# Head norms of the 64-wide branches taken from PSUM, with the squares on ScalarE

## The edit

ScalarE no longer copies a query or key projection of `na` and `diff` to SBUF; it writes its squares to one of two scratch buffers. VectorE sums the squares and multiplies the projection, read from its PSUM bank, by the result of the power, into SBUF. The bank's next user waits for that multiply (`heads_normed`) where it waited for the copy (`proj_read`). ScalarE waits, before it overwrites a scratch buffer, for the norm of two tiles earlier; VectorE takes over the wait for the turned keys. The `mla` branch stays as it was.

```diff
@@ gemm_first (TensorE)
-                        banks[t] = k.bank_of[(*key, t)] = split_bank(k.proj_read, *key, t)
+                        banks[t] = k.bank_of[(*key, t)] = split_bank(k.heads_normed, *key, t)
@@ project (TensorE)
+                reader = k.heads_normed if branch != "mla" and part in "kq" else k.proj_read
                 gemm_split((branch, l, part), cols,
-                           [((branch, l, part, t), t, (k.proj_read, branch, l, part, t)) for t in tiles_of(l, kind)])
+                           [((branch, l, part, t), t, (reader, branch, l, part, t)) for t in tiles_of(l, kind)])
@@ project (ScalarE)
-                    dst, src = k.head_rows[:, t, 0:512], bank
-                    if part == "q" and t in tiles_of(l, "kv"):
-                        wait(k.turned, branch, l, "k", t, 1)
-                activate(dst, src, ACT.Copy).then_inc(k.proj_read.sem, k.proj_read.step(branch, l, part, t))
+                    if len(squared) >= 2:
+                        wait(k.heads_normed, *squared[-2])
+                    activate(k.head_squares[branch][:, len(squared) % 2, :], bank, ACT.Square).then_inc(k.proj_read.sem, k.proj_read.step(branch, l, part, t))
+                    squared.append((branch, l, part, t))
@@ head_norm (VectorE)
                 wait(k.proj_read, branch, l, part, t)
+                if part == "q" and t in tiles_of(l, "kv"):
+                    wait(k.turned, branch, l, "k", t, 1)
+                bank = k.bank_of[branch, l, part, t].rearrange("p (h d) -> p h d", h=8)
+                sq = k.head_squares[branch][:, squares[0] % 2, :].rearrange("p (h d) -> p h d", h=8)
+                squares[0] += 1
+                then(v.tensor_reduce(k.ss[:, 0:8], sq, X_AXIS, ALU.add))
+                rstd(k.ss[:, 0:8], dim, branch, l, part, t)
+                v.tensor_tensor(k.head_rows[:, t, 0:512].rearrange("p (h d) -> p h d", h=8), bank,
+                                k.ss[:, 0:8].unsqueeze(2).to_broadcast([P, 8, dim]), ALU.mult)\
+                    .then_inc(k.heads_normed.sem, k.heads_normed.step(branch, l, part, t))
+                wait(k.heads_normed, branch, l, part, t)
+                return
@@ build_program
+        k.head_squares = {"na": split(y_flat[:, 2048:3072], 2), "diff": split(pp[:, 0:1024], 2)}
```

More of the change, by code:

```diff
@@ L1053, in scalar_program @@
                 expert(2 * i + j, False)
+    squared = []
     for l in range(LAYERS):
@@ L1096, in project @@
                 bank = k.bank_of[branch, l, part, t]
[L1097 to L1102, removed]
-                else:
-                    dst, src = k.head_rows[:, t, 0:512], bank
-                    if part == "q" and t in tiles_of(l, "kv"):
-                        wait(k.turned, branch, l, "k", t, 1)
-                activate(dst, src, ACT.Copy).then_inc(k.proj_read.sem, k.proj_read.step(branch, l, part, t))
+                if part in ("v", "ckv", "cq"):
+                    dst, src = {"v": (k.v[:, t, :], bank), "ckv": (k.ckv_rows[:, t, :], bank[:, 0:288]),
+                                "cq": (k.cq_rows[:, t, :], bank[:, 0:384])}[part]
+                    activate(dst, src, ACT.Copy).then_inc(k.proj_read.sem, k.proj_read.step(branch, l, part, t))
+                else:
+                    if len(squared) >= 2:
+                        wait(k.heads_normed, *squared[-2])
+                    activate(k.head_squares[branch][:, len(squared) % 2, :], bank, ACT.Square).then_inc(k.proj_read.sem, k.proj_read.step(branch, l, part, t))
+                    squared.append((branch, l, part, t))
                 if (branch, part, t) == ("na", "k", 1):
@@ L1678, in vector_program @@
         xn_reader[t] = (("h", 0), 2 + t, 1)
+    squares = [0]
     all_rows = lambda t: k.ctx_rows[:, t, :] if t < 2 else k.x_rows[:, t - 2, :]
@@ L1702, in vector_program, with head_norm @@
                 h_low(l, t)
-        def head_norm(branch, part, t):
+        def head_norm(branch, part, t, squares=squares):
             dim = QK_DIM[branch]
```

## What the kernel has to compute

```python
def rms_norm_2(x, g):
    xf = x.astype(jnp.float32)
    y = xf * lax.rsqrt(jnp.mean(xf * xf, axis=-1, keepdims=True) + EPS)
    return (y * g.astype(jnp.float32)).astype(x.dtype)
...
    (na_q, na_k, na_v, cq, ckv, k_rope, dq, dk, dv, z, gm) = jnp.split(h @ w_in_l, split_points, axis=-1)
    na_q = rms_norm_2(na_q.reshape(lead + (NA_HEADS, HEAD_DIM)), na_q_g)
    na_k = rms_norm_2(na_k.reshape(lead + (NA_HEADS, HEAD_DIM)), na_k_g)
...
    dq = rms_norm_2(dq.reshape(lead + (DIFF_HEADS, 2, DIFF_D)), diff_q_g)
    dk = rms_norm_2(dk.reshape(lead + (DIFF_HEADS, 2, DIFF_D)), diff_k_g)
...
        d_q = apply_rope(d_q, cos_d, sin_d)
        d_k = apply_rope(d_k, cos_d, sin_d)
```

## The kernel as it stood

| What | Value |
|---|---|
| median of 3 runs | 2139.96 us (2139.28 to 2156.98) |
| the profiled execution's own time | 2140.98 us |
| its span in the trace | 2139.2 us |
| TensorE matmul busy | 1857.7 us (87%) |
| VectorE busy | 719.9 us (34%) |
| ScalarE busy | 555.9 us (26%) |
| GpSimd busy | 535.2 us (25%) |
| chain that ended last, by engine | PE 71%, DVE 10%, POOL 9%, issue 4%, ACT 4%, DMA 2% |

### Its profile

One profiled execution on the slowest core, in us unless ns is written; L12 is line 12 of the kernel. 1 busy time (PEld: TensorE's weight loads), 2 busy tenths in 40 slices (PEclk: granted clock), 3 DMA queues, 4 the chain that ended last, 5 costly groups with the idle time before them and its releaser, 6 DMA issues.

```text
span 2139.2 us, 21358 instructions
## 1 busy us (share of the span) xinstructions
PE 1857.7 (87%) x8370; PEld 1274.0 (60%) x8370; DVE 719.9 (34%) x1313; ACT 555.9 (26%) x975; POOL 535.2 (25%) x300
## 2 busy tenths in 40 slices
PE   7788988699996999997699999978789986799887
PEld 5575664434433876785477775654676673567554
DVE  3232121321215343115352433532553224334342
ACT  1210012000002245122261224412234422423422
POOL 0220000000005221133511451211351343355233
PEclk9899999799998999999799999989889997899899
DMA  7542310799994220122001234124313231033143
GB/s 288 195 157 79 131 66 0 294 394 393 396 394 122 92 66 15 57 80 81 20 23 65 71 104 153 60 79 117 108 59 99 71 122 39 20 118 107 51 140 106
DMA packets 142076, 269.20 MB, mean 126 GB/s; under 512 B 22688, under 2 KB 27040, under 8 KB 141984
## 3 DMA queue, kind: packets, MB, share of 16 engines
q1 hardware_dynamic: 141984, 267.92, 36.1%
HBM read 266.86 MB, written 1.05 MB: 125 GB/s over the span
## 4 chain that ended last, share of the span: by engine, by line
PE 71%; DVE 10%; POOL 9%; issue 4%; ACT 4%; DMA 2%; POOLq 0%; SPq 0%; DVEq 0%; ACTq 0%
PE bank L362 8%; PE bank L363 8%; PE bank L364 8%; PE bank L853 6%; PE bank L420 5%; PE bank L432 5%; PE bank L767 5%; PE bank L443 5%; PE bank L789 5%; PE bank L657 5%; PE bank L677 3%; POOL small L1874 3%; POOL probs L1950 2%; PE bank L632 2%; POOL split_ring L1905 1%
## 5 line engine op out<-in xcount | busy, mean ns | idle before, releaser
L1905 POOL TENSOR_TENSOR split_ring<-weights_qt_kt,split_ring 128x2048 fp32r<-128x2048 f32 (+2 forms) x56 | 245.7, 4393 | 677.1 <-ACT split_ring L887 677.1
L362 PE MATMUL bank<-split_ring,h_hi 128*128 128x512 f32 (+2 forms) x896 | 363.1, 405 | 23.9 <-DVE h_lo L1287 8.7
L363 PE MATMUL bank<-split_ring,h_hi 128*128 128x512 f32 (+2 forms) x896 | 346.4, 387 | 0.0
L364 PE MATMUL bank<-split_ring,h_lo 128*128 128x512 f32 (+2 forms) x896 | 346.2, 386 | 0.0
L1874 POOL TENSOR_TENSOR small<-small 128x8 f32<-128x8 f32 (+3 forms) x79 | 93.4, 1183 | 514.9 <-DVE small L1248 514.3
L362 PEld LDWEIGHTS bank<-split_ring,h_hi 128*128 128x128 f32 x896 | 172.2, 192 | 66.6 <-issue 13.8
L363 PEld LDWEIGHTS bank<-split_ring,h_hi 128*128 128x128 f32 x896 | 172.5, 192 | 38.3 <-issue 8.1
L364 PEld LDWEIGHTS bank<-split_ring,h_lo 128*128 128x128 f32 x896 | 171.9, 192 | 32.6
L887 ACT ACTIVATE split_ring<-weights_qt_kt 128x2048 fp32r<-128x2048 f32 (+2 forms) x76 | 140.1, 1848 | 119.0 <-DMA weights_qt_kt<-in_w_in 84.1
L432 PE MATMUL bank<-ht,weights_qt_kt 128*128 128x256 f32 x640 | 146.1, 392 | 5.0 <-DVE ht L1271 5.0
L443 PE MATMUL bank<-const,probs 128*128 128x128 f32 x608 | 106.3, 297 | 47.9 <-DVE y L1280 15.4
(11 more groups left out here) (215 smaller groups left out, 2237.1 us busy)
## 6 DMA issues: line engine op xcount, KB each, us to landing
weights_qt_kt<-in_w_in SPq DMA_DIRECT2D x60, 1024.0 KB, 5.1
weights_qt_kt<-in_w_gate_flat SPq DMA_DIRECT2D x16, 2048.0 KB, 14.3
weights_qt_kt<-in_w_up_flat SPq DMA_DIRECT2D x16, 2048.0 KB, 18.5
weights_qt_kt<-in_w_down_flat SPq DMA_DIRECT2D x16, 2048.0 KB, 17.3
weights_qt_kt<-in_w_ada SPq DMA_DIRECT2D x12, 2048.0 KB, 8.0
weights_qt_kt<-in_w_in SPq DMA_DIRECT2D x7, 2048.0 KB, 9.9
weights_qt_kt<-in_w_br SPq DMA_DIRECT2D x12, 1024.0 KB, 6.5
weights_qt_kt<-in_w_kv SPq DMA_DIRECT2D x4, 2048.0 KB, 8.1
```

What stands on the lines that cost most here:

```text
L362: nc.tensor.matmul(out, h_hi, w_hi[:, c, :], start=(kt == 0), stop=False)
L363: nc.tensor.matmul(out, h_hi, w_lo[:, c, :], start=False, stop=False)
L364: mm = nc.tensor.matmul(out, h_lo, w_hi[:, c, :], start=False, stop=(kt == KT_D - 1))
L1905: g.tensor_tensor(k.split_ring[:, slot, 0:n], k.pool6[:, slot * SLOT:slot * SLOT + n], k.split_ring[:, slot, HALF:HALF + n].bitcast(F32), ...
```

## Timing with the edit

The changed kernel takes 2194.7 us (median, 2192.61 to 2199.98) against 2140.54 us before: slower by 54 us, where 17 were forecast. The profiled execution spans 2192.9 us against 2139.2.

The account below looks back on a forecast made before the run. It took TensorE's matmuls to bound the neighbourhood branch and the head norms to bound the differential k. Terms 10 + 6 + 2 - 0.7 made +17 us, so 2157 us, range 2145 to 2165.

Parts of the forecast that it names:

- a hold of the banks: Projections in the na and differential branches: PSUM bank comes free at the norm's multiply, not the copy; +17 us in sum.
- A wait of 6 us for v's tile 3: Differential v: tile 3 needs the bank of k's tile 3, reached at 1228.4 but free near 1234.5; stands 6 us.
- z's tile 3, also put at 6 us: Differential gate projection, layer 0: z's tile 3 waits for q's tile 3 behind a rotary step, +6 us.
- a wait costs what it lasts: Whole sum: TensorE's waits entered as idle time alone, 10 + 6 + 2 us, with no term for a slower clock.
- the two k and v terms: Differential branch, both layers: q starts at 1253.3 instead of 1248.3 after v's wait, +5 us each, +10 together.
- A wait of 2 us: Neighbourhood branch, layer 0: the gate projection z waits about 2 us.
- The fourth's norm ends some 3 us sooner: Differential k: squaring off VectorE saves 0.70 us on each of two tiles, 1.71 on the third; fourth norm 3 us sooner.
- And so would k's heads: Differential k: the heads, bound by the head norms, would also end some 3 us sooner.
- its other outcome, 2133 us without any wait: Strongest opposite case: norms end before banks are wanted, leaving shorter norm chains, 3 + 3 + 0.7 us; no separate chance given.
- q of the last layer: Layer 1 has two q tiles and two other banks for z: no wait, -0.7 us.

## Looking back

### Why the prediction was wrong

It said slower, by 17 us, from a hold of the banks, and gave 0.76 to a change within 1%; measured are 54 us, over 2%. The direction and the wait that it named were right. Its sum priced a wait at its own length, left out the waits of the neighbourhood v, and had no term for the clock.

- **Main cause, as forecast in kind.** The PSUM bank of a query or key projection is held until the norm's multiply, and TensorE's next projection waits for it. With the squares kept on ScalarE, but a copy to SBUF put back and the bank freed by ScalarE again, the kernel took 2137.4 us against 2194.7, and TensorE's 23.5 us of waiting for the multiply were gone; with the hold put alone into the kernel before, it took 2186.2.
- **A wait of 6 us for v's tile 3, the fourth of the differential v.** Measured 5.1 us in either layer, for the cause that was named: GpSimd's rotary step of tile 2 stands ahead of tile 3's power. z's tile 3, also put at 6 us, waited 5.2 us.
- **The first step that failed: a wait costs what it lasts.** The sum booked idle time only. Behind each 5 us wait the granted clock was 0.50 and the matmuls came every 0.43 us and not every 0.23 until it rose again. The differential k and v took 8.5 us longer with 5.5 of waiting, q and z 9.4 with 6.0. With the turning, which gave back 1.3 us, the two k and v terms are 14.4 us and not 10, and z's is 9.4 and not 6. The Trainium skill, in TensorE: Matmul & The Clock Gate, "HAM oscillation — how this bites in real kernels", describes this: waits between bursts of matmuls let the clock fall, and the next burst starts at the low level. The trace agrees, with 0.43 against 0.23 us for each matmul.
- **The neighbourhood branch.** A wait of 2 us was forecast for its z in layer 0; it waited 1.8 us in two parts, and the stage took 2.7 us more with the clock at its full level, so a short wait too costs more than it lasts. For its v the sum had no term, and no reason was given. Its third and fourth tile waited 1.9 and 0.9 us in layer 0 and its third 1.9 us in layer 1, where the clock was then at half for 3.4 us; the stages took 3.5 and 3.8 us more. That is 7.3 us that the sum lacked.
- **The largest term that was missing: 23.4 us in a stage that the diff doesn't touch.** The neighbourhood attention of layer 0 took 97.2 us instead of 73.8, because for 51 us TensorE was granted 1.2 GHz while busy without a gap. It is not a wait and not new work, and the sum had nothing for it. With a few transposes ahead of it doubled and every wait kept, it took 73.8 us and the kernel 2176.9. With the hold put alone into the kernel before, TensorE waited 32.4 us for the multiply and not 23.5, and the attention took 73.8 us in the traced execution. With transposes doubled in the kernel before, and no wait added, seven of ten executions lost 21 to 32 us at a lower granted clock. So the new waits are neither enough for the fall nor needed for a loss of its size. The change brought it on in four of four executions by its times and clocks, most likely by shifting the attention's start; what makes a start fall or not stays open.
- **The gain.** "The fourth's norm ends some 3 us sooner" held: counted from the start of the differential k, it ended 3.2 us sooner in layer 0. "And so would k's heads" did not: q started only 1.3 us sooner behind v, since the turning of four tiles became the bound. The sum had booked it so; its other outcome, 2133 us without any wait, had counted 3.
- **Outside the sum, small.** The differential attention ran 4.7 us shorter in layer 0 and 2.2 longer in layer 1. In layer 0 the granted clock was 0.50 from 1300.2 to 1310.4 us in the kernel before and 1.00 throughout in the changed one.

Together: 14.4 + 9.4 + 2.7 + 7.3 + 23.4 - 1.3 (q of the last layer, forecast at 0.7) - 4.7 + 2.2 = 53.4 of the 53.7 us. Without the attention's half clock the forecast would still have been 13 us short, for what the waits cost beyond their length and the neighbourhood v.

### What to carry to other kernels

Reading a value from PSUM and not from a copy saves work for one engine, but it stretches the bank's life over everything between: here a sum, a power on another engine, and that engine's rotary step of the tile before. Count who waits for the bank next, with the slowest tile of the chain in order, before taking the copy away; 28 copies of 0.6 us on ScalarE, which was busy 26% of the time, kept 23.5 us of waiting off TensorE. And book a wait of TensorE with the slow matmuls behind it: here 5.5 us of standing in a stage cost 8.5.

### What the runs showed of the hardware that was not expected

TensorE can stay at the half clock for 51 us while the trace shows it busy throughout (20.00 of 20.00 us in two windows). Whether it does is not settled by the waits ahead; the start of the stage is what differed in the traces (782.4 to 784.0, 791.6 and 795.2 us without a fall, 788.3 and 788.4 with one). These are TensorE's first instructions of the attention, from the timeline, with the idle time ahead of each in brackets; first the kernel before, then the changed one:

```profile
783.69 1.13 PE L767 MATMUL bank<-weights_qt_kt 64*128 64x256 f32 x4 [0.72 <-ACT weights_qt_kt L887]
785.57 0.44 PE L443 MATMUL bank<-const,probs 128*128 128x128 f32 x2 [0.76 <-ACT probs L887]
785.94 0.70 PE L767 MATMUL bank<-weights_qt_kt 64*128 64x256 f32 x2
786.57 0.44 PE L443 MATMUL bank<-const,probs 128*128 128x128 f32 x2
```

```profile
788.33 1.13 PE L768 MATMUL bank<-weights_qt_kt 64*128 64x256 f32 x4 [0.72 <-ACT weights_qt_kt L888]
790.21 0.52 PE L443 MATMUL bank<-const,probs 128*128 128x128 f32 x2 [0.76 <-ACT probs L888]
790.66 1.22 PE L768 MATMUL bank<-weights_qt_kt 64*128 64x256 f32 x2
791.81 0.69 PE L443 MATMUL bank<-const,probs 128*128 128x128 f32 x2
```

The same matmuls with the same idle times of 0.72 and 0.76 us; in the one the clock stays, in the other it falls at about 790.5, and a pair of 0.44 us takes 0.69. The Trainium skill says in TensorE: Matmul & The Clock Gate, "What's actually happening", that the clock is gated by how busy the engine has been of late. The fall, right behind the stretch from 782 to 790 in which TensorE was busy 5.68 of 8 us, agrees with that as far as it goes. But the kernel before was busy 5.75 of 8 us in the same stretch (777.3 to 785.3) and the one with the hold alone 5.65 of 8 (785.3 to 793.3), and neither fell, so this share alone does not decide (the windows of these two, in this order, stand below). In the note on HAM trace caveats under "Seeing it yourself" the Trainium skill also warns that such records can be unreliable; here the durations of the matmuls confirm them.

```profile
777.30:785.30 8.00, 5.75 (x39) 3.94 (x37) 0.78 (x2) 6.40 (x11) 0.00 (x0) 1.00 0.40 131
```

```profile
785.30:793.30 8.00, 5.65 (x39) 3.87 (x37) 0.78 (x2) 6.49 (x12) 0.00 (x0) 1.00 0.39 131
```

Why one start falls and another does not, and what ends the stretch, stays open. The kernel before is not free of such falls either. Its trace has a shorter one, at the start of the differential attention of layer 0: TensorE was busy 9.50 of 9.5 us from 1300.5 to 1310.0 at a granted clock of 0.50. And four of its 32 executions took 2156.7 to 2160.2 us, with mean granted clocks of 0.924 to 0.926 where those are on record, against 2136.7 to 2145.5 us and 0.932 to 0.936 for the others; no trace of such a one was taken.
